# Who sends the blocks, when freed weights are asked for, and when one tile's weights are split, in a hybrid DeltaNet and latent-attention step

**Trace summary.** The page is one execution under the profiler, slowest core; times in us unless marked ns, Lnnn a source line. Parts: engine busy times, 40 slices in busy tenths (PEclk is TensorE's granted clock), DMA queues, the critical chain, the costliest instruction groups (busy, mean ns, idle before and its releaser), DMA issues. The chain is left out here.

```text
span 1175.2 us, 15540 instructions; the slowest of 8 cores (1149.2 to 1175.2 us)
## 1 busy us (share of the span) xinstructions
PE 1043.2 (89%) x6284; PEld 912.7 (78%) x6284; DVE 491.2 (42%) x967; ACT 323.7 (28%) x769; POOL 183.1 (16%) x109
## 2 busy tenths in 40 slices
PE   6987999999999999975869789989997679999996
PEld 4656888888888888774869789888986558876995
DVE  6874454353343343121625533463565752222012
ACT  5631213211111111020314433553442352221000
POOL 4630000000000000031404314431403600000000
PEclk9988999999999999988889898999998789999887
DMA  7344122122122113186372733563240630000861
GB/s 226 121 115 144 54 72 83 61 72 90 55 72 90 56 47 114 57 260 166 125 194 61 180 79 122 130 181 78 65 151 19 154 154 1 1 1 1 323 215 38
DMA packets 66934, 124.19 MB, mean 106 GB/s; under 512 B 16528, under 2 KB 42192, under 8 KB 64560
## 3 DMA queue, kind: packets, MB, share of 16 engines
q1 hardware_dynamic: 59280, 112.13, 33.0%
q10 hardware_dynamic: 7584, 11.08, 2.5%
HBM read 108.81 MB, written 13.29 MB: 104 GB/s over the span
## 5 line engine op out<-in xcount | busy, mean ns | idle before, releaser
L471 PE MATMUL proj_acc<-proj_hn_hi,proj_w_hi 128*128 128x512 f32 (+1 forms) x640 | 251.7, 393 | 18.4 <-DVE proj_w_lo L371 12.9
L471 PE MATMUL proj_acc<-proj_hn_lo,proj_w_hi 128*128 128x512 f32 (+1 forms) x640 | 250.8, 392 | 0.0
L471 PE MATMUL proj_acc<-proj_hn_hi,proj_w_lo 128*128 128x512 f32 (+1 forms) x640 | 250.5, 391 | 0.0
L371 DVE TENSOR_TENSOR proj_w_lo<-early_w_raw,proj_w_hi 128x512 fp32r<-128x512 f32 (+1 forms) x84 | 71.3, 855 | 222.8 <-ACT proj_w_hi L315 222.8
L471 PEld LDWEIGHTS proj_acc<-proj_hn_hi,proj_w_hi 128*128 128x128 f32 (+1 forms) x640 | 119.5, 187 | 47.4 <-issue 15.1
L1258 PE MATMUL gdn_fill<-early_hn_own,early_w_raw 128*128 128x133 f32 (+1 forms) x896 | 113.2, 288 | 40.9 <-DMA early_w_raw<-in_w_tiles 39.4
L1258 PEld LDWEIGHTS gdn_fill<-early_hn_own,early_w_raw 128*128 128x128 f32 x896 | 110.2, 199 | 42.4 <-issue 42.4
L471 PEld LDWEIGHTS proj_acc<-proj_hn_hi,proj_w_lo 128*128 128x128 f32 (+1 forms) x640 | 119.6, 187 | 27.0 <-issue 0.7
L471 PEld LDWEIGHTS proj_acc<-proj_hn_lo,proj_w_hi 128*128 128x128 f32 (+1 forms) x640 | 119.6, 187 | 26.7 <-issue 0.6
L315 ACT CAST proj_w_hi<-early_w_raw 128x512 fp32r<-128x512 f32 (+1 forms) x84 | 50.8, 612 | 232.0 <-PE proj_acc L471 189.2
L1921 PE MATMUL mixo_acc<-all_mix,mixo_ring 128*128 128x133 f32 x448 | 63.5, 310 | 0.0
(11 more groups left out here) (305 smaller groups left out, 1588.8 us busy)
## 6 DMA issues: line engine op xcount, KB each, us to landing
early_w_raw<-in_w_tiles SPq DMA_DIRECT2D x96, 512.0 KB, 8.2
mixo_ring<-in_w_out_tiles SPq DMA_DIRECT2D x14, 1024.0 KB, 5.7
proj_region<-in_xT SPq DMA_DIRECT2D x16, 512.0 KB, 3.8
gdn_Lrep<-scratch_blocks SPq DMA_DIRECT2D x16, 512.0 KB
scratch_k<-all_mix ACTq DMA_DIRECT2D x8, 512.0 KB, 2.6
scratch_v<-all_mix ACTq DMA_DIRECT2D x8, 512.0 KB, 2.6
gdn_kv<-scratch_k SPq DMA_DIRECT2D x8, 512.0 KB, 12.0
gdn_kv<-scratch_v SPq DMA_DIRECT2D x8, 512.0 KB, 14.2
```

Of the source, the lines that this page charges most:

```text
L371: DVE.done(dve.tensor_tensor(w_lo[:, i % SPLIT, :, 0:n], raw_quarter(f, q)[:, :, 0:n], w_hi[:, i % SPLIT, :, 0:n].bitcast(F32), ALU.subtract),
L471: last = pe.matmul(acc_of(t, c)[0:n, :], w[:, i, k % QK, 0:n], h[:, k, cut(c)], start=(k == 0 and j == 0), stop=(k == KT - 1 and j == 2))
```

**Timings so far.**

| | before |
|---|---|
| time, median of 3 runs | 1173.17 us (1171.56 to 1175.31) |
| profiled execution | 1177.01 us, span of its slowest core (5) 1175.2 us |
| spans of the 8 cores | 1149.2 to 1175.2 us |
| TensorE matmul busy | 1043.2 us, 89% |
| VectorE, ScalarE, GpSimd busy | 491.2, 323.7, 183.1 us |
| granted TensorE clock, by core | 0.927 to 0.952 of full speed |
| window 160 to 400 us (projection) | TensorE busy 240.00 of 240, clock 1.00 |
| window 490 to 520 us | TensorE busy 20.50 of 30, clock 0.90 |
| window 520 to 560 us | TensorE busy 23.73 of 40, clock 0.84 |
| window 600 to 640 us | TensorE busy 33.13 of 40, clock 0.88 |

**Computes.**

```python
hproj = rmsnorm(x, ln_in_w) @ w_in                     # 2048 -> qkv, z_g, b, a, cq, ckv, kr, z_m
qkv, new_conv = causal_short_conv(qkv, conv_buf, w_conv)   # conv_buf is cstate in the kernel
...
lmat = jnp.where(strict, jnp.einsum('bhnid,bhnjd->bhnij', k_beta, k) * decay, 0.0)
tmat = lax.linalg.triangular_solve(lmat + eye, eye, left_side=True, lower=True)
u, w = tmat @ (v * beta), tmat @ (k_beta * exp(g))
...
def step(s, xs):                                        # over the chunks, in order
    v_new = u_c - w_c @ s
    o_c = (q_c * exp(g_c)) @ s + a_c @ v_new
    s = s * exp(g_last) + k_dec.T @ v_new
...
y = x + jnp.concatenate([o_g, o_m], axis=-1) @ w_out
```

**Change tried.** Four things are altered. ScalarE asks for the six constants at the start of its part of `delta_rule`. SyncE asks for `cstate` right after the first keys, then for the weights that the first 64 fill steps free, and only then for what it asked for before. SyncE sends all eight blocks, and the reloads of `RELOADED` are in three parts: those of the hooks "start" and "y", those of the hook "X" (from slot 0 on) between the sending of the blocks and the wait for them, and the others after the blocks have been fetched. In `project`, the fourth tile's quarters 0 and 1 are split before the chain of the norm's reciprocal root and quarters 2 and 3 right after it, instead of after the first two tiles have been moved out.

```diff
--- before.py
+++ after.py
@@ -319,12 +319,16 @@
                 split_x(k)
                 for n in SPLIT_AT.get(k, ()):
                     high(*SPLITS[n])
+            for q in range(2):
+                high(FRONT, q)
             DVE.wait(act, 0, "var1")
             ACTS.done(act.activation(rstd_b[:], act_out[:, 1], ACT.Sqrt), 0, "root")
+            for q in range(2, QUARTERS):
+                high(FRONT, q)
             tok_v = side[1][:, 0:2 * W].rearrange("p (c x) -> p c x", x=BA)
             for t in range(N):
                 b = t % 2
-                if FRONT - 1 <= t and t + 1 < N:
+                if FRONT <= t and t + 1 < N:
                     for q in range(QUARTERS):
                         high(t + 1, q)
                 if t in nth_conv:
@@ -416,6 +420,8 @@
             for c in range(2):
                 PE.wait(dve, 0, f"ssq{c}")
                 DVE.done(dve.tensor_scalar(act_out[:, 1, cut(c)], side[c][:], 1.0 / D_MODEL, EPS, ALU.mult, ALU.add), 0, f"var{c}")
+            for q in range(2):
+                low(FRONT, q)
             ACTS.wait(dve, KT - 1, "sq")
             own(KT - 1, "l")
             ACTS.wait(dve, 0, "root")
@@ -562,7 +570,7 @@
             count = FILL_STEPS.get((c, hook), 0)
             for step in range(done, done + count):
                 if step % HK == HK - 1:
-                    place[step // KT, step // HK % 2] = (c, hook in ("start", "y"))
+                    place[step // KT, step // HK % 2] = (c, 0 if hook in ("start", "y") else 1 if hook == "X" and c >= 0 else 2)
             done += count
     return place
 
@@ -711,6 +719,14 @@
         @block.sync
         def _(sp):
 
+            def fill_weights(c, part):
+
+                for n in range(len(FILL) - RAW // 2):
+                    for u in range(2):
+                        if RELOADED[n, u] == (c, part):
+                            PE.wait(sp, n, f"w{u}")
+                            load_weights(sp, early, a, N_WHOLE + RAW // 2 + n, u)
+
             def load(c, *names):
 
                 PE.wait(sp, c - 3, "kS1")
@@ -725,8 +741,8 @@
             for u in range(2):
                 sp.wait_ge(stored[u], 16 * (len(range(u, N_WHOLE, 2)) - 1))
             load(0, "k")
-            for dst, src in ((upper, "upper"), (lower, "lower"), (neg, "neg"), (level, "level"), (onehot, "onehot"), (member, "member")):
-                sp.dma_start(dst[:], a[src]).then_inc(consts_in, 16)
+            sp.dma_start(cstate[:], a["cstate"][:, 0:HEADS]).then_inc(cstate_in, 16)
+            fill_weights(-2, 0)
             pair_in_place(0)
             load(1, "k")
             sp.dma_start(prod[:], a["preset"][:, None, :].to_broadcast([P, HEADS, WIDE])).then_inc(preset_in, 16)
@@ -739,24 +755,16 @@
                 pair_in_place(3)
                 sp.dma_start(S_in[:], a["ssm"].rearrange("h k v -> k h v")).then_inc(state_in, 16)
                 load(1, "v")
-                sp.dma_start(cstate[:], a["cstate"][:, 0:HEADS]).then_inc(cstate_in, 16)
-
-            def fill_weights(c, before_bounce):
-
-                for n in range(len(FILL) - RAW // 2):
-                    for u in range(2):
-                        if RELOADED[n, u] == (c, before_bounce):
-                            PE.wait(sp, n, f"w{u}")
-                            load_weights(sp, early, a, N_WHOLE + RAW // 2 + n, u)
 
             def bounce(c):
 
                 DVE.wait(sp, c, "L1")
                 if c >= 2:
                     sp.wait_ge(blocks_in[1], 16 * (c - 1))
-                for b in range(NB // 2):
+                for b in range(NB):
                     rows = slice(BASE * b, BASE * b + BASE)
                     sp.dma_start(blocks_d[c % 2, b], lmat[rows, c % 2, :, rows]).then_inc(blocks_out, 16)
+                fill_weights(c - 2, 1)
                 sp.wait_ge(blocks_out, 16 * NB * (c + 1))
                 DVE.wait(sp, c - 1, f"m{BASE - 1}")
                 n = BASE // 2
@@ -768,12 +776,15 @@
             def slot(c, live):
                 if live(c + 3) and c + 3 >= 2:
                     load(c + 3, "k", "v")
-                fill_weights(c, True)
+                if c >= 0:
+                    fill_weights(c, 0)
                 if live(c + 2):
                     bounce(c + 2)
+                else:
+                    fill_weights(c, 1)
                 if c == -2:
                     load_rest()
-                fill_weights(c, False)
+                fill_weights(c, 2)
 
                 if c == FILL_LAST + 1:
                     projected(sp)
@@ -859,6 +870,8 @@
 
         @block.scalar
         def _(act):
+            for dst, src in ((lower, "lower"), (upper, "upper"), (neg, "neg"), (onehot, "onehot"), (member, "member"), (level, "level")):
+                act.dma_start(dst[:], a[src]).then_inc(consts_in, 16)
             act.wait_ge(consts_in, 16 * CONSTS)
             for dst, src in ((upper_r, upper), (ident_r, ident), (neg_r, neg)):
                 act.copy(dst[:], src[:]).then_inc(rounded, 1)
@@ -913,14 +926,6 @@
                 for b in range(NB):
                     last = scaled(x[:], Y[:, c % 2, :, BASE * b:BASE * b + BASE], member[:, b:b + 1])
                 ACTS.done(last, c, "Yx")
-
-            def send_blocks(c):
-                DVE.wait(act, c, "L1")
-                if c >= 2:
-                    act.wait_ge(blocks_in[1], 16 * (c - 1))
-                for b in range(NB // 2, NB):
-                    rows = slice(BASE * b, BASE * b + BASE)
-                    act.dma_start(blocks_d[c % 2, b], lmat[rows, c % 2, :, rows]).then_inc(blocks_out, 16)
 
             act.wait_ge(ones_set, 2)
 
@@ -976,8 +981,6 @@
                         last = act.activation(sqT[:, h % SQ], o[:, c % 2, h], ACT.Square, accum_out=oss[:, h:h + 1])
                         if h % HF == HF - 1:
                             ACTS.done(last, c, f"osq{h // HF}")
-                if live(c + 2):
-                    send_blocks(c + 2)
                 if c == -2:
                     DVE.wait(act, 0, "mean")
                     ACTS.done(act.activation(rstd_q, rstd_q, ACT.Sqrt), 0, "root")
```

**Effect.** Run time went down by 3.9%.

The changed kernel takes 1127.8 us (median of four runs, 1125.7 to 1130.1) against 1173.39 us. The ratio is 0.9612, 95% interval 0.9587 to 0.9636: 45.5 us less, between 42.7 and 48.5. Two more runs of it, at 1136.2 and 1143.6 us, had one die over 1% longer than the other at a lower clock and are left out, as such runs are throughout.

A forecast was written before the change was run, and what follows sets the result against it. TensorE, 89% busy, was taken to bound the kernel, with its idle time to be won: 28 + 16 + 6.6 + 5, about 55 us, 53 after loss on the slowest core, giving 1120 us, range 1100 to 1142.

The forecast's parts named there:

- the wait of 17.9 us: Slot -1: put down to the query norm on VectorE, really a wait for the cstate DMA; goes with cstate asked for early.
- the whole 8.0 us wait: At 509 us: asking for freed weights first removes this wait of 8.0 us.
- what comes back: Slots -2 and -1: part returns, as the last two query pairs' and next fills' weights queue on the same DMA engines.
- took 28 off: Slots -2 and -1 together: 28 us less, the first wait of 10.5 us included.
- 16 forecast: Later slots: 16 us less, from waits of 20.9 us together that should mostly go, as other waits surface.
- the late half of ScalarE's sends: Later slots: ScalarE sends four blocks only at 685.9 us; all eight on SyncE asks for freed weights some 10 us earlier.
- 6.6 forecast: Projection: the wait of 6.6 us for the fourth tile's split weights goes.
- the stall terms: Waits removed: 28 us in slots -2 and -1, 16 us in the later slots, 6.6 us in the projection.
- The forecast counted 5 us: After stalls the granted clock is lower; fewer stalls give back about 5 us more.
- the sum for a mean core, 55 us: Whole kernel: 28 + 16 + 6.6 + 5, about 55 us, before the loss on the slowest core.
- some of it lost on whichever core is then slowest: Whole kernel: last step, taking the sum from about 55 us to 53 us.
- The way to the other side: Slots: SyncE stands in TensorE's first 64 fill steps and before fetching blocks, the solve starves, 1180 us; slower 0.03.

**Why the time came out inside the range, and eight microseconds less was gained than forecast.**

The main cause of the gain is that TensorE stopped waiting for loads that SyncE had asked for too late. SyncE makes its requests in program order and stands still at each of its waits. On the mean core TensorE's idle time fell from 121.0 to 85.1 us, in three stretches, and the experiments tie each to its edits:

- Slots -2 and -1, 23.1 us shorter (idle -18.0). The forecast read the wait of 17.9 us, which the profile put down to the norm on VectorE, as a wait for cstate, a load of 12 KB asked for behind 3 MB of others. That is shown: the kernel before with that request alone moved took 0.9892 of its time, 12.7 us less, and the changed kernel with it put back waited 21.65 us again. The forecast that asking for the freed weights first would win the whole 8.0 us wait after the first 48 fill steps came about half true. With that order put back the wait returned (10.8 us on the mean of the four faster-clocked cores, those at 0.87 or more in these slots), but that for the third query pair's weights shrank from 9.8 to 4.7 us, and the stretch grew by 6.4 us on these cores and by 2.4 on the four slower-clocked ones. ScalarE's share of the sends, put back alone, made the stretch 4.9 us longer on cores of like clock, with a wait of 9.2 us for fill weights in slot -1. The forecast went wrong in what comes back: of the three waits here (17.9, 8.0 and 10.5 us) it let 8 us return and took 28 off, where 18.0 us of idle time went. TensorE of the changed kernel waits 7.6 to 14.6 us for the third pair's weights on its ten faster-clocked cores. The DMA engines of the eight cores are 0.81 to 0.88 busy from 510 to 550 us, so a transfer put first there makes another one late; that they set the limit is argued from this and not shown.
- Slots 0 to 8, 19.1 us shorter (idle -12.4), against 16 forecast. The forecast named the late half of ScalarE's sends, 12.7 us behind SyncE's, as what held up the freed weights. The mechanism holds but is looser than forecast, and the term was 3.6 us too large as idle time. With ScalarE's sends alone put back idle time in these slots was 17.3 us, with the reloads alone put back behind the fetch 16.1, with both put back 27.3, against 16.5 with neither. Either edit moves the requests ahead of need in these slots, and only their absence together costs there: 16.7 us per core, 10.8 of it idle time.
- The projection, 9.0 us shorter (idle -6.4), against 6.6 forecast, with the clock counted apart. The kernel before with the early split alone took 0.9923 of its time, 9.1 us less.

One part of the change, that ScalarE and not SyncE asks for the six constants, was not tried alone. These requests took SyncE 3.6 us (497.5 to 501.1 us in the kernel before), ahead of the weights of the query pairs; what their move is worth stays open.

So the stall terms, 28, 16 and 6.6 us, add up to 50.6, and 35.9 us of idle time went: this is where the gain fell short. The clock made up for part of it. The forecast counted 5 us, and 18 of the 53.9 us by which the mean core's profile shortened is busy time. Part is the lower clock after a stall that the forecast had in mind. Part is that more cores happened to be granted a high clock in the profile after (six of eight at 0.90 to 0.93 in slots -2 and -1, where four at 0.84 to 0.86 were the best before), and that differs between executions of one kernel: run again, the changed kernel had four of each, and its mean core took 2.6 us more in these slots together. Over 22 timed executions of the kernel before and six of the changed one the mean core went from 1159.8 to 1115.9 us, which leaves an estimate of 8 us for the clock (44 less 36). How it divides is not settled.

That the sum for a mean core, 55 us, meets the 53.9 us of the two profiles is therefore luck: the stall terms were 15 us too large, and these two executions make the gain of the mean core 10 us larger than the timed ones do. The last step, "some of it lost on whichever core is then slowest", took off 2 us, and nothing was lost. The slowest core lies 14.2 us above the mean core in 22 executions of the kernel before and 10.9 us above it in six of the changed kernel; the two profiles alone, with 9.9 and 15.3 us, show it the other way round.

The clock of a core shows in its time on both sides. Cores with a clock of 0.81 late in slot -1 and in slot 0 take 277.6 to 281.0 us for slots 0 to 8 in the changed kernel (six cores of two executions, mean 279.2), the others 269.1 to 271.3 (ten cores, mean 270.7). Before the change the four cores with the lowest clock took 292.9 us and the others 291.0. Of the 6.6 us by which this gap grew, 3.1 is idle time: before, a slower TensorE waited 3.9 us less (26.9 against 30.8), after it only 0.7 us less (15.9 against 16.6). The other half is a wider gap in busy time, 5.8 us before and 9.2 after. In slots -2 and -1 the gap went the other way, from 7.4 to 4.9 us.

The way to the other side, that SyncE standing in TensorE's fill steps would starve the solve, did not come: the blocks are fetched 6.8 us after the first send where it was 18.5.

The Trainium skill, "DMA: Bandwidth & Descriptors", section "Anatomy of one DMA — SWDGE (gpsimd) path", says that a wait on a semaphore happens on the issuing sequencer before dispatch and never in the DMA engines. The traces agree for the sequencer of SyncE: in the kernel before, SyncE asked for nothing from 675.7 us, when its four sends were out, to 691.7 us, while weights that TensorE had freed stood behind that wait in its program.

**What to carry to other kernels.**

When one engine asks for nearly all loads, read its program as a queue of requests and waits: a small load behind large ones, or a reload behind a round trip that depends on a third engine, shows up as a wait on quite another engine's name, so follow a long wait back through the idle time of its releaser. Where transfers are dense, expect a wait that is removed to come back in part at the next load. Compare cores of like clock, and the mean and the slowest core over several executions: one pair of profiles gave the mean core 10 us more than the timed executions did. And two edits against the same wait need not add: put both back, not only each alone, before calling either one needless.

**What was not expected of the hardware.**

The granted clock stayed at a value between 1.2 and 2.4 GHz while TensorE was busy throughout. Windows 590 to 640 us of the changed kernel, cores 4 and 0:

```profile
590.00:640.00 50.00, 50.00 (x398) 48.84 (x397) 26.20 (x97) 19.35 (x70) 13.18 (x6) 0.81 0.54 149
```

```profile
590.00:640.00 50.00, 50.00 (x451) 48.93 (x451) 25.54 (x90) 24.14 (x75) 25.49 (x12) 1.00 0.47 126
```

Core 4 is busy for all 50 us and gets 0.81 of full speed, in each stretch of 5 us alike; core 0 is as busy and gets 1.00. A run of 96 fill matmuls takes 13.57 us on the one and 11.39 on the other. All cores had been granted 0.99 on the mean of the projection ahead of this. The cores came in pairs: 4 and 5 in this execution, 2, 3, 6 and 7 when the same kernel ran again, so the place doesn't belong to a core's work. The Trainium skill, "TensorE: Matmul & The Clock Gate", section "Seeing it yourself", tells of a peak-current limit that takes a whole die to 13/16 of 2.4 GHz, that is 0.8125; the value agrees with the 0.81, but here two of a die's four cores had it and the other two ran at 1.00, so a pair can have it by itself. With one group of the weight reloads put back behind the fetch of the blocks cores 0 to 3, 6 and 7 had it, and with ScalarE sending half of the blocks all eight did. What chooses the pairs was not tried.

The early split has a side effect that costs nothing: ScalarE stands 15.21 us for the fourth tile's weights ahead of the norm's root, and the root starts at 89.44 us, where it was 82.23.

```profile
86.98 1.14 ACT L315 CAST proj_w_hi<-early_w_raw 128x512 fp32r<-128x512 f32 x2 [15.21 <-DMA early_w_raw<-in_w_tiles]
```

The first results move out 8.4 us later (102.93 against 94.51 us), but TensorE needs their banks only for the fifth tile, and it had no wait from 85 to 480 us.
